# A panel split, an ada sum and a bank release moved in a two-block transformer kernel

### Which function is being tuned?

```python
mod = (silu(c) @ w_ada + b_ada)                    # six vectors of 1024: shift1, scale1, gate1, shift2, scale2, gate2
h = rms_norm(x, norm1_w) * (1 + scale1) + shift1
proj = h @ w_in                                    # gq, gk, gv, gz, ga, gb, sq, sk, sv
qkv = silu(causal_depthwise_conv(concat(gq, gk, gv), conv_w))
q_g, k_g = l2_norm(heads(gq)), l2_norm(heads(gk))
...
def step(S, inp):                                  # gated delta rule, chunks of 64 tokens
    v_new = u_c - w_c @ S
    o = qd_c @ S + qk_c @ v_new
    S = S * dec_c + kd_c.T @ v_new
    return S, o
o_g = rms_norm(o_g, gdn_norm_w) * silu(heads(gz))
x = x + gate1 * (concat(o_g, o_s) @ w_out)
```

### What was edited?

Panels: both halves of ada panel 4 come ahead of projection panel 3 (`qkv3`) in the ring instead of behind it, and the large constants are issued just ahead of `qkv3`. The splits of the third panel (`qkv2`), the high part on ScalarE and the rest on VectorE, are made ahead of the loop over the first twelve tiles instead of in its first step. Ada sum 4 is made in two calls: the first half after `scale_half(1)`, the second ahead of the loop, where before it was made whole after the fourth convolution. A held output bank is given back when the next output tile has been filled, the last one after the loop.

```diff
         for i in range(6):
             cols_panel(f"qkv{i}", w_in, 256 * i)
-            if i in (3, 4, 5):
-                ada_panel(1 + i)
+            if i in (2, 4, 5):
+                ada_panel(max(4, 1 + i))
...
-        SPLIT_AT = (0, 2, 5, 7, 9, 11)
+        SPLIT_AT = (2, 5, 7, 9, 11)
...
                     if n % 2:
                         last.then_inc(*fill("go", n // 2))
-                        let_go("go", n // 2)
+                        if n > 1:
+                            let_go("go", n // 2 - 1)
                     if n % 2 and n > 1:
                         out_lengths(n // 2 - 1)
+
+            let_go("go", NB - 1)
...
-                if name == "ada40":
+                if name == "qkv3":
                     sp.dma_start(consts[:, CONST_FIRST:], a["consts"][:, CONST_FIRST:]).then_inc(sem("ld_const_rest"), 16)
...
+            split_hi()
             for m in range(14):
                 if m < 12:
                     conv_in(m)
...
-            def ada_sum(i):
+            def ada_sum(i, half=None):
...
-                for h in range(halves):
+                for h in range(halves) if half is None else (half,):
                     h = 1 if i == 3 else h
+                    if h and halves == 2:
+                        dve.wait_ge(*done("adapart", i))
                     dve.wait_ge(*ada_loaded(i, h))
...
-                    if h < halves - 1:
-                        dve.wait_ge(*done("adapart", i))
...
             scale_half(1)
+            ada_sum(4, 0)
             ada_mod(1)
             h1_rest(1)
...
+            ada_sum(4, 1)
+            split_lo()
             for m in range(12):
                 conv4(m)
...
-                if m in (3, 5, 7, 9):
-                    ada_sum(4 + (m - 3) // 2)
+                if m in (5, 7, 9):
+                    ada_sum(5 + (m - 5) // 2)
             ada_sum(8)
```

### Where does the old version spend its time?

One profiled execution on the slowest core, in us unless ns is written; L12 is line 12 of the kernel. 1 busy time (PEld: TensorE's weight loads), 2 busy tenths in 40 slices (PEclk: granted clock), 3 DMA queues, 4 the chain that ended last, 5 costly groups with the idle time before them and its releaser, 6 DMA issues.

```text
span 1243.4 us, 19952 instructions
## 1 busy us (share of the span) xinstructions
PE 1218.1 (98%) x8398; PEld 994.4 (80%) x8398; DVE 708.4 (57%) x1040; ACT 492.7 (40%) x774; POOL 107.5 (9%) x152
## 2 busy tenths in 40 slices
PE   6999999999999999999999999999999999999998
PEld 4777878878888888888888889898876778888886
DVE  6699978655476553333333567768665554333344
ACT  4343643664346222212222343215475662322232
POOL 4000005511030000000000110000012310000000
PEclk9999999999999999999999999999999999999999
DMA  9557711003033542243322342333123025333311
GB/s 342 211 189 222 237 35 37 3 4 104 2 101 103 169 158 78 79 127 102 102 77 64 98 136 78 102 93 83 49 69 81 1 73 140 89 90 106 106 34 68
DMA packets 149928, 125.58 MB, mean 101 GB/s; under 512 B 15952, under 2 KB 133489, under 8 KB 149712
## 3 DMA queue, kind: packets, MB, share of 16 engines
q1 hardware_dynamic: 148416, 121.98, 32.3%
q0 software_dynamic: 1232, 2.07, 0.6%
q10 hardware_dynamic: 192, 0.27, 0.1%
HBM read 122.20 MB, written 2.10 MB: 100 GB/s over the span
## 4 chain that ended last, share of the span: by engine, by line
PE 86%; DVE 9%; ACT 2%; issue 2%; DMA 1%; DVEq 0%; POOL 0%; ACTq 0%
PE bank L611 50%; PE bank L913 6%; PE bank L718 4%; PE bank L1386 4%; PE bank L1356 4%; PE bank L1420 4%; DVE post L2212 2%; DVE arena L2331 2%; PE bank L1275 2%; DVE wlo L2180 1%; PE bank L749 1%; PE bank L1102 1%; PE bank L669 1%; PE bank L1311 1%; PE bank L1328 1%
## 5 line engine op out<-in xcount | busy, mean ns | idle before, releaser
L611 PE MATMUL bank<-hsplit,whi 128*128 128x512 f32 (+1 forms) x1840 | 541.4, 378 | 1.9 <-DVE wlo L2180 1.9
L611 PEld LDWEIGHTS bank<-hsplit,whi 128*128 128x128 f32 x1840 | 334.9, 188 | 73.4 <-issue 9.5
L611 PE MATMUL bank<-hsplit,wlo 128*128 128x512 f32 (+1 forms) x920 | 346.1, 376 | 0.0
L2180 DVE TENSOR_TENSOR wlo<-ring,whi 128x2048 fp32r<-128x2048 f32 (+4 forms) x100 | 200.4, 2005 | 175.1 <-ACT whi L1625 174.8
L1625 ACT ACTIVATE whi<-ring 128x2048 fp32r<-128x2048 f32 (+4 forms) x100 | 168.6, 1686 | 122.8 <-DVE xT L2579 53.3
L611 PEld LDWEIGHTS bank<-hsplit,wlo 128*128 128x128 f32 x920 | 172.9, 188 | 32.3
L611 PE MATMUL bank<-a_split,whi 128*128 128x512 f32 x340 | 104.7, 389 | 0.0
L611 PEld LDWEIGHTS bank<-a_split,whi 128*128 128x128 f32 x340 | 63.8, 188 | 13.3
L611 PE MATMUL bank<-a_split,wlo 128*128 128x512 f32 x170 | 66.1, 389 | 0.0
L1568 POOL TENSOR_TENSOR acc<-acc,tb 128x512 f32<-128x512 f32 x12 | 17.7, 1478 | 424.5 <-ACT tb L1883 424.5
L1629 ACT ACTIVATE a_split<-tb 128x512 fp32r<-128x512 f32 x22 | 13.8, 632 | 88.1 <-DVE tb L2629 87.9
(11 more groups left out here) (488 smaller groups left out, 1793.8 us busy)
## 6 DMA issues: line engine op xcount, KB each, us to landing
ring<-in_w_in_dram SPq DMA_DIRECT2D x22, 1024.0 KB, 5.3
ring<-in_w_in_dram SPq DMA_DIRECT2D x34, 512.0 KB, 5.2
ring<-in_w_ada_dram SPq DMA_DIRECT2D x16, 1024.0 KB, 5.1
ring<-in_w_gate_dram SPq DMA_DIRECT2D x11, 1024.0 KB, 5.3
ring<-in_w_up_dram SPq DMA_DIRECT2D x11, 1024.0 KB, 5.4
ring<-in_w_down_dram SPq DMA_DIRECT2D x8, 768.0 KB, 4.7
ring<-in_w_down_dram SPq DMA_DIRECT2D x8, 640.0 KB, 4.2
hscratch<-in_w_ada_dram SPq DMA_DIRECT2D x4, 1024.0 KB, 14.7
```

Source lines behind the costliest of these rows:

```text
L611: last = mm(o[0:m, 0:n], w[:, k, c0:c0 + m], rhs(s, k), start=k + i == 0, stop=k == kn - 1 and i == 2)
L2180: split_lo = splitter(dve, None, lambda lo, src, hi: tt(lo, src, hi, ALU.subtract))
```

### How long did it take before?

| what | before |
|---|---|
| median of 3 runs | 1245.25 us (1245.01 to 1246.96) |
| the profiled execution: time, span | 1245.2 us, 1243.4 us |
| TensorE matmul busy | 1218.1 us (98%) |
| VectorE busy | 708.4 us (57%) |
| ScalarE busy | 492.7 us (40%) |
| mean granted TensorE clock | 0.999 |
| busy in 56 to 126 us: TensorE, VectorE, ScalarE | 69.7, 66.9, 29.0 us |

### What was predicted before the run?

TensorE was taken to bound the kernel through the first projections, busy almost without a gap from 49 to 164 us. The terms, 2.7 less 1.2 less 1.2, gave plus 0.3 us: 1245.5 us, no change, range 1242.7 to 1247.4.

### Did it help?

The edit hardly moved the run time (+0.16%).

| | before | changed |
|---|---|---|
| median | 1245.69 us (22 runs) | 1247.69 us (1247.02 to 1248.93, 22 runs) |
| ratio, 95% interval | | 1.0016 [1.0010, 1.0023], so 1.2 to 2.9 us slower |
| the profiled execution: time, span | 1245.2, 1243.4 us | 1247.46, 1245.5 us |
| TensorE busy | 1218.1 us | 1218.1 us |

What follows compares the result with a forecast made beforehand.

Steps and rivals of the forecast that it cites:

- the load's price: At the first head-length matmul: the fourth projection panel's later load makes TensorE start 2.7 us later, at 71.3 us.
- one gain: In the first projections: VectorE, 3 to 5 us ahead, takes away the longer wait for a low part, 1.2 us.
- an output bank held a block longer: At the next state tile: it no longer takes a bank that ScalarE is still reading, 1.2 us less.
- the first half of ada sum 4: Ahead of 48.99 us: about 2.8 us of work fits VectorE's 5.2 us idle time if its panel lands by 46.
- the way to slower that was named: Near 51 us: ada panel lands 2 to 3 us later than expected, its sum holds TensorE; 1248.2 us, slower 0.09.
- The chain of third split, load, ScalarE's order and TensorE's wait: First projections: load starts about 60.4 us, lands in 5.3, ScalarE's high part runs 65.7 to 67.7, matmul starts at 71.3.

### Why was the prediction wrong: the load's price came out as forecast, one gain was cut off and one cost was missing?

The kernel was forecast at 1245.5 us, no change, with a range to 1247.4; it took 1247.69, 2.0 us more than before. The main cause is the fourth projection panel's late load. Its ring slot is now that of the third panel, so the load starts only when VectorE has split that one (61.38 us; before, it was issued by 35.3 us). ScalarE, in order, waits 2.93 us for it ahead of the first silu, and TensorE waits 3.4 us for the square behind it, at the first head-length matmul. With ScalarE's split of that panel moved two tiles later (and VectorE's one tile later), the load as late as before, the wait was 0 and the kernel took 1242.76 us against 1245.33 before the change. With the third panel's split put back to where it was, and so the load made later still, the wait grew to 4.88 us and the kernel took 1250.4 us.

The changed kernel was profiled twice; the terms of the sum, as predicted and as each profile shows them:

| term (us) | predicted | first profile | second profile |
|---|---|---|---|
| wait at the first head-length matmul, more than the 0.34 before | +2.7 | +3.04 | +2.87 |
| matmuls behind it at half the clock | none | 0 | +1.56 |
| wait for a low part (VectorE's share of a panel's split) near 164 us (1.15 before) | -1.2 | -0.41 | -0.49 |
| an output bank held a block longer (chunk loop, 13.90 before) | -1.2 | -1.59 | -1.58 |
| sum | +0.3 | +1.04 | +2.36 |
| span against before | | +2.1 | +2.4 |

Right: the first half of ada sum 4 fits VectorE's idle time (its panel landed at 45.3, about 45 was said), so the way to slower that was named, a late ada panel, did not come. The chain of third split, load, ScalarE's order and TensorE's wait was right link by link, 0.2 to 0.3 us too short. The gain of the bank was right and came out a little larger: with the banks alone held longer in the kernel before, the chunk loop took 1.59 us less and the kernel 1243.95 us.

Wrong, first: VectorE would be "some 3 to 5 us ahead, which should take away the longer of the two waits for a low part, 1.2 us". VectorE was ahead (at its eleventh convolution 2.2 us in the first profile, 117.38 instead of 119.62, and 1.3 in the second), but the wait fell by 0.4 to 0.5 only. The lead met the next limit at once. The low part of the first sq panel (the queries of the sliding-window attention) needs ScalarE's high part. That had waited for the panel's load, and now waited for TensorE's sk tile (the keys) and for ScalarE's copy and square of it; TensorE itself was 3.7 us late by then, so VectorE stood idle 5.7 us ahead of that low part instead of 1.4. With the high part put ahead of the copy and square, the wait vanished. The step that failed is that a wait was priced by the lead of the engine named as its releaser, without asking what would release that engine next.

The trace of the kernel before already had the answer. ScalarE's lines there, the square of the sk tile and the high part:

```profile
130.81 0.63 ACT L1713 ACTIVATE tb<-acc 128x512 f32<-128x512 f32 x1
131.79 1.92 ACT L1625 ACTIVATE whi<-ring 128x2048 fp32r<-128x2048 f32 x1 [0.35 <-DMA ring<-in_w_in_dram]
```

Only 0.35 us lay between the end of the square and the panel's coming, so an earlier panel alone could bring little more than that of the 1.15 us. With the banks alone held longer, a change that comes only after 300 us, TensorE had the sk tile ready 0.34 us later than in the profile before, and ScalarE did not wait for the panel at all:

```profile
131.15 0.64 ACT L1716 ACTIVATE tb<-acc 128x512 f32<-128x512 f32 x1
131.84 1.92 ACT L1628 ACTIVATE whi<-ring 128x2048 fp32r<-128x2048 f32 x1
```

The wait for the low part was 0.81 us there. So some 0.3 of the 0.4 to 0.5 us can be scatter between executions and need not be the change.

Wrong, second: the prediction priced the wait as idle time alone. In the second profile the clock was at half for some 3.5 us behind it, and 1.56 us went there; with the wait of 4.88 us the two head-length matmuls took 1.90 instead of 1.02 us. Of the changed kernel's 22 timed executions 19 show a mean granted clock of 0.997 or 0.998, of 27 of the kernel before 3 do. The Trainium skill says on the page TensorE: Matmul & The Clock Gate, section What's actually happening, that the clock gate lets half of the pulses through by default, that activity releases it, and that its trace events show two levels only. The traces agree on both levels (1.00 and 0.50).

Not settled: how much of the 2.0 us between the medians is the clock. Without it the terms come to 1.04 us: against the forecast 0.3, the low part's smaller gain adds 0.8, the longer wait for the square 0.3, and the bank takes off 0.4. The rest is the clock or scatter. The first profile, at full clock, was as long for other reasons: its first loads came later (the same operation of VectorE at 49.68 instead of 48.99 us) and its solve stage idled 1.6 us in two places instead of 1.0. Both vary between executions of kernels that are alike up to there: the same matmul of TensorE near 20 us starts between 19.56 and 20.35 us in the seven profiles, the idle time in the solve stage is 0.8 to 1.6 us. The times do not tell the two apart: the three timed executions of the changed kernel with a mean clock of 0.999 or 1.000 took 1247.46, 1247.72 and 1247.73 us, so they were not clearly shorter than the rest, whose median is 1247.66 us.

### What carries over to other kernels?

A panel moved ahead in a ring of slots pushes another one behind a later release: write down for each panel that moves which split frees its slot, add the landing time, and look which in-order engine meets the load first. A lead given to the engine that a wait names is worth only what lies between the old releaser and the next one (here 0.35 of 1.15 us), so find the next one before taking the whole wait as gain. A load that must come late costs nothing if its consumer takes it up behind the work that others wait for: moving the split of one panel two tiles later on ScalarE, and one on VectorE, took about 4.4 us off the changed kernel.

### What did the runs show of the hardware?

A single wait of TensorE of 3.2 to 4.9 us in an otherwise full stretch can be followed by half the clock, and it is not the same in every execution:

| TensorE idle | executions profiled | granted clock behind it | next head-length matmul after |
|---|---|---|---|
| 0 to 0.34 us | before (0.34), and with the fourth panel's split taken later (0) | 1.00 | 6.62 us (before) |
| 3.38 us | changed, first profile | 1.00 | 6.63 us |
| 3.17 us | first sq panel's high part moved ahead | 1.00 | 6.62 us |
| 3.21 us | changed, second profile | 0.50 from about 73 to 76.5 us | 8.19 us |
| 4.88 us | third split put back | 0.50 from 72 to about 79 us | 9.18 us |

The 1.28 us that ScalarE's table load takes in every trace agrees with the 1283 ns of the Trainium skill, page ScalarE: Activation LUTs, section What ACT_TABLE_LOAD costs; the drain of about 1380 ns that the page adds does not show: in the changed kernel silu starts 0.02 us after the load, and the load 0.02 us after the end of the high part before it.
